# Latent attention in a transformer block: one row of 32 query blocks, scores and probabilities in fixed pairs of banks

## The diff under test

All 32 query blocks run as one row, numbered `m` across the heads. Banks 0 and 1 are set aside for scores, banks 2 and 3 for turned probabilities; each pair is read as one strip of 768, so a block has one maximum, one exponential with one sum, and one copy. Four banks are left for the projections and the output. Steps of the next head's projections stand at set places in each block, the keys of the head after it in the last one. The taps yield after every instruction, and each block has its number of them (`TAP_STEPS_BLOCK`); 45 taps now lie in the gate stage. Order within a block: transposes, the next block's scores, a projection step, the values, a second step.

```diff
+    def both(self, b, n):
+        return self.psum[:, b:b + 2, :].rearrange("p b t -> p (b t)")[:, 0:n]
...
-MLA_ORDER = "aapapapapapaap"
...
-TAP_STEPS = (0, 3, 4, 4, 2, 4, 4, 4)
-TAP_STEPS_GATES = 22
-TAP_STEPS_LEFT = DT * 11 - sum(TAP_STEPS) - TAP_STEPS_GATES
+TAP_STEPS = (0, 9, 12, 12, 6, 12, 12, 12)
+TAP_STEPS_GATES = 45
+TAP_STEPS_BLOCK = (5, 3, 4, 3)
...
+BLOCKS = 8 * NT
+SCORES, TURNED = 0, 2
+def mla_order(turned, scores, project, values, centre):
+    heads = [project(h) for h in range(8)]
+    run(heads[0])
+    next(heads[1])
+    scores(0)
+    for m in range(BLOCKS):
+        h, n = divmod(m, NT)
+        turned(m)
+        if m + 1 < BLOCKS:
+            scores(m + 1)
+        steps = [h + 1, h + 1] if n < 2 else [h + 1] if n == 2 else [h + 2]
+        for i, to in enumerate(steps):
+            if to < 8:
+                next(heads[to])
+            if not i:
+                values(m)
+        if m == BLOCKS - 2:
+            centre()
...
+    K.reserve(SCORES, SCORES + 1, TURNED, TURNED + 1)
+    def project(h):
         w = K.use(pe, ("c_ukv", h))
         for i, (c0, n) in enumerate(KEY_PARTS):
             feature(K, pe, ("kn", h, i), w, 0, kv, KV_TAGS, n=n, c0=c0, held=True)
+        yield
+        def values_of(k):
             for i in (k, k + 1):
                 token(K, pe, ("vt", h, i), w, P, P, kv, KV_TAGS, i * P, held=True)
+        K.give(("kn", h, 0), ("kn", h, 1))
+        values_of(0)
+        yield
+        K.give(("vt", h, 0), ("vt", h, 1))
+        values_of(2)
+        yield
+        K.give(("vt", h, 2), ("vt", h, 3))
+        q = K.use(pe, ("c_uq", h))
+        feature(K, pe, ("cqr", h), q, P, qa, ["qa"], held=True)
+        feature(K, pe, ("cqn", h), q, 0, qa, ["qa"], held=True)
+        K.spent(q, ("cqn", h))
+        yield
         K.give(("cqr", h))
         pe.wait_ge(*K.emptied(("cqr", h)))
         rotary(("rot", h), B["turning"][:, :])
+        yield
+        values_of(4)
+        K.spent(w, ("vt", h, KT3 - 1))
+        K.give(("cqn", h), ("vt", h, 4), ("vt", h, 5))
+        yield
+    def scores(m):
+        h, n = divmod(m, NT)
+        q, to = slice(n * P, (n + 1) * P), K.both(SCORES, KEYS)
+        kn_hi, kn_lo = (B["side"][h % 2][name] for name in ("kn_hi", "kn_lo"))
+        if m:
+            pe.wait_ge(*K.at("exponential", m - 1))
+        else:
+            pe.wait_ge(*K.unused(SCORES))
+            pe.wait_ge(*K.unused(SCORES + 1))
+        for i in range(2):
+            pe.wait_ge(*K.emptied(("kn", h, i)))
+        pe.wait_ge(*K.emptied(("cqn", h)))
+        pe.wait_ge(*K.emptied(("ckr", 0)))
+        pe.wait_ge(*K.at("keys_turned", 1))
+        pe.wait_ge(*K.at("queries_turned", h))
+        for c0, width in KEY_PARTS:
+            keys = slice(c0, c0 + width)
+            mm(to[:, keys], B["qn_hi"][:, q], kn_hi[:, keys], start=True, stop=False)
+            mm(to[:, keys], B["qn_hi"][:, q], kn_lo[:, keys], start=False, stop=False)
+            mm(to[:, keys], B["qn_lo"][:, q], kn_hi[:, keys], start=False, stop=False)
+            mm(to[:, keys], B["qr"][:, q], B["kr_hi"][:, keys], start=False, stop=False)
+            last = mm(to[:, keys], B["qr"][:, q], B["kr_lo"][:, keys], start=False, stop=True)
+        last.then_inc(*K.inc("scored", m))
+    def turned(m):
+        if m:
+            pe.wait_ge(*K.at("copied", m - 1))
+        else:
+            pe.wait_ge(*K.unused(TURNED))
+            pe.wait_ge(*K.unused(TURNED + 1))
+        pe.wait_ge(*K.at("divided", m))
+        to = K.both(TURNED, KEYS)
+        for k in range(KT3):
+            tile = slice(k * P, (k + 1) * P)
+            last = pe.e.transpose(to[:, tile], B["prob"][m % 2][:, tile], K.ident)
+        last.then_inc(*K.inc("turned", m))
+    def values(m):
+        h, n = divmod(m, NT)
+        vt = B["side"][h % 2]["vt"]
+        if n == 0:
+            K.take(("co", h))
+            pe.wait_ge(*K.vacant(("co", h)))
+        pe.wait_ge(*K.at("copied", m))
+        for k in range(KT3):
+            pe.wait_ge(*K.emptied(("vt", h, k)))
+        for k in range(KT3):
+            last = mm(K.bank(("co", h))[:, n * P:(n + 1) * P], vt[:, k, :], B["prob_t"][:, k, :], start=k == 0,
+                      stop=k == KT3 - 1)
+        if n < NT - 1:
+            last.then_inc(*K.inc("valued", m))
+        else:
+            last.then_inc(*K.fill(("co", h)))
+            K.give(("co", h))
...
+    def scores(m):
+        h, n = divmod(m, NT)
+        stat = B["st"][:, m % 2, :]
+        ve.wait_ge(*K.at("scored", m))
+        step(ve.e.tensor_reduce(stat[:, 0:1], K.both(SCORES, KEYS), AX_X, MAX))
+        ts(stat[:, 1:2], stat[:, 0:1], -ATTN_SCALE, None, MUL).then_inc(*K.inc("soft_max", m))
+        if n == NT - 1 and h < 7:
+            queries_low(h + 1)
+        ve.wait_ge(*K.at("exponential", m))
+        if m >= 2:
+            ve.wait_ge(*K.at("divided", m - 2))
+        ve.e.reciprocal(stat[:, 3:4], stat[:, 2:3]).then_inc(*K.inc("reciprocal", m))
+        if n == NT - 1 and h < 7:
+            rotary_low(h + 1)
+        for i in range(TAP_STEPS_BLOCK[n] if h < 7 else 8):
+            next(taps, None)
...
+    def scores(m):
+        h, n = divmod(m, NT)
+        pb, stat, last = B["prob"][m % 2], B["st"][:, m % 2, :], n == NT - 1 and h < 7
+        if last:
+            ac.wait_ge(*K.at("scored", m))
+            queries_high(h + 1)
+        ac.wait_ge(*K.at("soft_max", m))
+        if m >= 2:
+            ac.wait_ge(*K.at("turned", m - 2))
+        act(pb, K.both(SCORES, KEYS), ACT.Exp, bias=stat[:, 1:2], scale=ATTN_SCALE, accum_out=stat[:, 2:3]).then_inc(
+            *K.inc("exponential", m))
+        if last:
+            rotary_high(h + 1)
+        ac.wait_ge(*K.at("reciprocal", m))
+        act(pb, pb, ACT.Copy, scale=stat[:, 3:4]).then_inc(*K.inc("divided", m))
+    def turned(m):
+        h, n = divmod(m, NT)
+        ac.wait_ge(*K.at("turned", m))
+        if m:
+            ac.wait_ge(*(K.at("valued", m - 1) if n else K.filled(("co", h - 1))))
+        act(B["prob_t"][:, :, :].rearrange("p k t -> p (k t)"), K.both(TURNED, KEYS), ACT.Copy).then_inc(
+            *K.inc("copied", m))
```

More of the change, by code:

```diff
@@ L405, in give, with reserve, release, unused @@
             self.free.append(self.bank_of[key][0])
+    def reserve(self, *banks):
+        for b in banks:
+            self.free.remove(b)
+    def release(self, *banks):
+        self.free.extend(banks)
+    def unused(self, b):
+        return self.sem(f"bank{b}_emptied"), self.n_filled[b]
+    def both(self, b, n):
+        return self.psum[:, b:b + 2, :].rearrange("p b t -> p (b t)")[:, 0:n]
     def bank(self, key):
@@ L2996, in b3_tensor @@
     K.enter(pe, "early")
-    def project_head(h):
+    K.reserve(SCORES, SCORES + 1, TURNED, TURNED + 1)
+    def project(h):
         w = K.use(pe, ("c_ukv", h))
@@ L3001, in project_head @@
             feature(K, pe, ("kn", h, i), w, 0, kv, KV_TAGS, n=n, c0=c0, held=True)
-        before = [("kn", h, 0), ("kn", h, 1)]
         yield
-        for k in range(0, KT3, 2):
-            K.give(*before)
+        def values_of(k):
             for i in (k, k + 1):
                 token(K, pe, ("vt", h, i), w, P, P, kv, KV_TAGS, i * P, held=True)
[L3008 to L3016, removed]
+        K.give(("kn", h, 0), ("kn", h, 1))
[7 more added lines that the diff above has]
+        feature(K, pe, ("cqr", h), q, P, qa, ["qa"], held=True)
@@ L3017, in project_head @@
+        feature(K, pe, ("cqn", h), q, 0, qa, ["qa"], held=True)
+        K.spent(q, ("cqn", h))
+        yield
         K.give(("cqr", h))
-        yield
         pe.wait_ge(*K.emptied(("cqr", h)))
         rotary(("rot", h), B["turning"][:, :])
-        K.give(("cqn", h))
         yield
[L3024 to L3074, removed]
-        yield
[L3076 to L3083, removed]
@@ L3092, in centre @@
         K.give(("mean",))
-        yield
-    run(mla_order(project_head, attend, centre))
+    mla_order(turned, scores, project, values, centre)
+    K.release(SCORES, SCORES + 1, TURNED, TURNED + 1)
     K.leave(pe, "pe", "mla")
@@ L3165, in convolve @@
                 m.then_inc(*(K.inc("vector_step") if i != HALO else K.inc("convolved", t)))
-                if n % 3 == 0:
-                    yield
-            yield
+                yield
     taps = convolve()
@@ L3187, in b3_vector, with queries_low, rotary_low, project @@
         ve.wait_ge(*gates_stored(K, i))
-    def project_head(h):
+    def queries_low(h):
+        ve.wait_ge(*K.at("qn_high", h))
+        tt(B["qn_lo"][:, :], K.bank(("cqn", h)), B["qn_hi"][:, :].bitcast(F32), SUB).then_inc(*K.empty(("cqn", h)))
+    def rotary_low(h):
+        low = slice(QK_ROPE, 2 * QK_ROPE)
+        ve.wait_ge(*K.at("qr_high", h))
+        tt(B["qr"][low, :], B["turning"][low, :], B["qr"][low, :].bitcast(F32), SUB).then_inc(
+            *K.inc("queries_turned", h))
+    def project(h):
         b = B["side"][h % 2]
-        yield
-        yield
         for i, (c0, n) in enumerate(KEY_PARTS):
```

(97 more changed lines are left out.)

## The program it belongs to

```python
def mla_attend(q_nope, q_rope, k_nope, k_rope, v):
    s = (jnp.einsum('bqhd,bkhd->bhqk', q_nope, k_nope)
         + jnp.einsum('bqhr,bkr->bhqk', q_rope, k_rope))
    p = jax.nn.softmax(s.astype(jnp.float32) * ATTN_SCALE, axis=-1).astype(v.dtype)
    return jnp.einsum('bhqk,bkhd->bqhd', p, v)

# third_block, last layer
att_x = blocked_mla(qn_x, qr_x, k_nope, k_rope, v_all) @ w_o_mla[l]
y_conv_x = conformer_conv(conv_x, w_dw[l], b_dw[l], ln_g[l], ln_b[l], w_pw[l])
x = x + mx[2] * merge_branches(y_conv_x, att_x, gt_x, w_out[l])
```

## Where the time went without the edit

| what | value |
|---|---|
| time, median of 3 runs | 3865.11 us (3856.93 to 3869.02) |
| time of the profiled execution | 3857.81 us |
| span of the profiled execution | 3856.5 us |
| mean granted TensorE clock, share of full speed | 0.959 |
| TensorE busy | 3490.4 us (91%) |
| VectorE busy | 2325.6 us (60%) |
| ScalarE busy | 1538.5 us (40%) |
| 3040 to 3280 us, inside the attention: granted clock in windows of 40 us | 0.83 to 0.96 |

### One profiled run, no edit

How to read it: one execution, slowest core, us unless ns; L and a number is a source line. 1 busy time by engine, 2 the same in 40 slices (tenths; PEclk the granted TensorE clock), 3 DMA queues, 4 the chain that set the end, 5 groups by cost and what they waited for, 6 DMA issues and landing times.

```text
span 3856.5 us, 40721 instructions
## 1 busy us (share of the span) xinstructions
PE 3490.4 (91%) x16578; PEld 2863.4 (74%) x16578; DVE 2325.6 (60%) x3141; ACT 1538.5 (40%) x2169; POOL 488.4 (13%) x203
## 2 busy tenths in 40 slices
PE   6888899997899988999999989999799678899998
PEld 5777678876777776888786777887677667677886
DVE  5777755557687767775665237554559874433434
ACT  5665432225666653222344233223442344423222
POOL 0000000001222210000223420001233101230000
PEclk9999999998999998999999999999999889999999
DMA  3111122222223222332210224322223001322221
GB/s 132 55 55 44 55 77 99 98 79 88 83 89 97 89 82 99 133 129 98 83 55 22 88 87 171 144 106 78 81 77 130 31 18 41 120 88 88 98 88 65
DMA packets 58106, 331.88 MB, mean 86 GB/s; under 512 B 5840, under 2 KB 8064, under 8 KB 23104
## 3 DMA queue, kind: packets, MB, share of 16 engines
q1 hardware_dynamic: 57920, 329.28, 24.2%
HBM read 320.72 MB, written 8.53 MB: 85 GB/s over the span
## 4 chain that ended last, share of the span: by engine, by line
PE 70%; DVE 17%; ACT 10%; issue 2%; DVEq 0%; DMA 0%; POOL 0%; POOLq 0%; ACTq 0%; SPq 0%
PE banks L541 10%; PE banks L542 10%; PE banks L543 10%; PE banks L562 9%; PE banks L564 9%; PE banks L563 9%; DVE c_acc L3163 4%; ACT m_EW L302 2%; ACT w_hi L302 2%; ACT work L302 2%; DVE w_lo L520 1%; ACT L297 1%; DVE work L655 1%; PE banks L3068 1%; PE banks L893 1%
## 5 line engine op out<-in xcount | busy, mean ns | idle before, releaser
L562 PE MATMUL banks<-u_hi,w_hi 128*128 128x512 f32 x1664 | 658.0, 395 | 41.1 <-DVE u_lo L603 27.6
L302 ACT ACTIVATE w_hi<-stage 128x2048 fp32r<-128x2048 f32 (+4 forms) x268 | 487.0, 1819 | 484.4 <-PE banks L543 392.6
L563 PE MATMUL banks<-u_lo,w_hi 128*128 128x512 f32 x1664 | 654.3, 393 | 0.0
L564 PE MATMUL banks<-u_hi,w_lo 128*128 128x512 f32 x1664 | 654.1, 393 | 0.0
L520 DVE TENSOR_TENSOR w_lo<-stage,w_hi 128x2048 fp32r<-128x2048 f32 (+1 forms) x183 | 419.3, 2292 | 208.9 <-ACT w_hi L302 208.1
L520 POOL TENSOR_TENSOR w_lo<-stage,w_hi 128x2048 fp32r<-128x2048 f32 (+1 forms) x85 | 341.2, 4016 | 1585.6 <-ACT w_hi L302 1585.6
L541 PE MATMUL banks<-u_hi,w_hi 128*128 128x512 f32 (+1 forms) x1224 | 494.3, 404 | 15.2 <-DVE u_lo L603 11.9
L542 PE MATMUL banks<-u_lo,w_hi 128*128 128x512 f32 (+1 forms) x1224 | 481.9, 394 | 0.0
L543 PE MATMUL banks<-u_hi,w_lo 128*128 128x512 f32 (+1 forms) x1224 | 481.5, 393 | 0.0
L562 PEld LDWEIGHTS banks<-u_hi,w_hi 128*128 128x128 f32 x1664 | 317.0, 191 | 116.7 <-issue 51.0
L564 PEld LDWEIGHTS banks<-u_hi,w_lo 128*128 128x128 f32 x1664 | 316.3, 190 | 67.3
(11 more groups left out here) (393 smaller groups left out, 5800.0 us busy)
## 6 DMA issues: line engine op xcount, KB each, us to landing
stage<-weights SPq DMA_DIRECT2D x244, 1024.0 KB, 4.8
m_decayed<-running_sums SPq DMA_DIRECT2D x32, 512.0 KB, 5.2
ff_mod_w<-mod_weights SPq DMA_DIRECT2D x13, 1024.0 KB, 6.9
ffn_mod_w<-mod_weights SPq DMA_DIRECT2D x11, 1024.0 KB, 7.0
gates<-work SPq DMA_DIRECT2D x8, 512.0 KB, 4.6
stage<-weights SPq DMA_DIRECT2D x4, 768.0 KB, 4.2
stage<-weights SPq DMA_DIRECT2D x8, 384.0 KB, 3.2
stage<-weights SPq DMA_DIRECT2D x9, 256.0 KB, 3.2
```

Source lines behind the costliest of these rows:

```text
L302: return self.e.activation(out, in_, func, **more)
L562: pe.e.matmul(dst[j], hi, X.hi[:, k, :], start=k == 0, stop=False)
L563: pe.e.matmul(dst[j], hi, X.lo[:, k, :], start=False, stop=False)
L564: m = pe.e.matmul(dst[j], lo, X.hi[:, k, :], start=False, stop=k == w.kt - 1)
```

## Timing with the edit

The edit saved 0.95% of the run time.

The changed kernel takes 3826.48 us (median of 4 runs, 3824.22 to 3826.98) against 3862.39 us for the kernel before on the same chip: a ratio of 0.9905, with a 95% interval of 0.9888 to 0.9923. The profiled execution took 3824.22 us and its span is 3822.9 us, 33.6 us less than before.

A forecast was written before the change was run, and what follows sets the result against it. With no engine full in the attention, TensorE's waits (73.3 us) were taken to set the end; gains of 10, 12, 10 and 12 us, about 44 us together, gave 3821 us, range 3787 to 3848.

The forecast's parts named there:

- the sign: Whole kernel: the change makes it faster, chance 0.86; same 0.08, slower 0.06.
- a block would go from about 9 to about 8 us: Attention row: blocks of about 8 us where they took about 9.
- the first head's keys would be freed of the taps ahead of them: Attention start: ten to sixteen fewer taps on VectorE ahead of these keys return about 10 of 14.3 us.
- banks of their own would bring 12 of the 15.0 us: Attention transposes waiting for low keys: own banks for scores and turned probabilities, instead of a shared ring, return 12 us.
- Turning the next head's queries a block earlier: TensorE's wait for turned queries in the attention: turning them earlier returns 10 of 15.4 us.
- the sum: TensorE's attention waits of 73.3 us: gains of 10, 12, 10 and 12 us, together about 44 us.
- Merging maximum and exponential: Each attention block: one maximum and one exponential replace two each, returning 12 of 28.6 us.
- a ring of some 7 us a block: Each attention block: transposes, scores, maximum, exponential, reciprocal and division in turn take some 7 us, limiting the gain.
- The projections as the limit: Attention blocks: uneven projections, with a queries step longer than the gap and value tiles awaiting banks, keep blocks at about 8 us.
- The strongest way to the other side: Attention: five taps ahead of a maximum (4.2 us) cost 48 us over 32 blocks, ending near 3903 us; slower 0.06.

## Afterwards

### Why the prediction was right, and where its reasons were not

The forecast was 3821 us, the measured time is 3826.48 us, inside the range; the sign and the size were right. The main cause of the gain is that the new row of blocks is shorter in itself: with the convolution's taps left out of the attention in both kernels, the changed one takes 3789.0 us and the one before 3834.1 us, 45.0 us less. The largest part of that is the row running across heads: without the taps, letting each head's first scores wait for the last value products of the head before cost 34.2 us. The taps then take back 8.1 us: they cost the changed kernel 37.4 us and the one before 29.3 us. By the way these differences are taken, 45.0 - 8.1 = 36.9 us is the measured gain (35.9 us beside the other runs of the kernel before).

How the gain splits depends on the taps, though. With all taps in place, the changed kernel with the row cut at each head took 3828.36 us, still 36.3 us less than the kernel before beside it (3864.65 us): without taps its row is only 10.8 us shorter than the old one, but its taps cost 5.1 us where the old one's cost 29.3 us. So with the taps where they were, the row across heads won 34.2 us and lost 32.3 us of them to dearer taps; nearly the whole measured gain would have been there without it.

- That a block would go from about 9 to about 8 us was right: the distance from one head's end to the next is 33.6 us after and 36.2 us before, which is 8.4 and 9.05 us a block.
- That the first head's keys would be freed of the taps ahead of them was right as a mechanism: their wait fell from 14.3 to 3.0 us. But the step that booked it as 10 us of gain doesn't hold by itself. With the taps' new numbers alone in the kernel before, the wait fell to 5.7 us and the time stayed (3862.45 against 3866.66 us, ratio 0.9995 with an interval that holds 1): the taps moved behind the keys stand ahead of something else, and the row grew from 288 to 300 us.
- That banks of their own would bring 12 of the 15.0 us in which transposes waited for the low keys failed in the same way. With separate rings of banks, and the keys written out a step sooner, but nothing else, the kernel before took 3871.7 us against 3866.66 us; the transposes no longer waited for the low keys, but 5.7 us more for the division, and products for the value tiles 8.1 us for ScalarE.
- Turning the next head's queries a block earlier was counted as 10 of the 15.4 us of waiting ahead of the heads' first scores. That wait is gone, but what this is worth by itself was not shown: the kernels with the row cut at each head don't have it either, as their queries are still turned early.
- The largest effect without the taps is no term of the sum, which put it at nothing: that the next head's scores stand ahead of this head's last value products. Cutting the row there brought the waits of the transposes for ScalarE from 17.2 to 39.6 us and cost 34.2 us. With the taps in their places the cut cost only 2 us: it brings that gap back, and takes away the 17.3 us of waiting for the output's bank, and the taps there took less time beside GpSimd's work (109 of them 86.0 us, where 108 took 95.7 us).
- Merging maximum and exponential was counted as 12 us. With both split again the changed kernel took 3840.18 us, 11 to 14 us more: right. But the wait it was to be taken from hardly fell (28.6 to 27.0 us); it came in 17 pieces where it had 10.
- Why it would not be more was put down to a ring of some 7 us a block, with uneven projections that stretch it to 8. The 7 us were right: without the taps a block takes 27.9 / 4 = 7.0 us. The projections as the limit failed: with them unchanged and the same taps at 3, 6, 4 and 2 to a block, and not 5, 3, 4 and 3, the kernel took 3794.98 us, 31 to 34 us less, at 29.4 / 4 = 7.35 us a block. The limit was where the taps stand in VectorE's queue; up to 11.3 us of this gain may be that the moved taps ran less beside GpSimd's work.
- The strongest way to the other side, five taps ahead of a maximum holding up the ring, did happen. It did not decide the sign, as the kernel before paid 29.3 us for its taps too (those just ahead of the first keys included); of that the sum counted only some 10 us, at the first keys.

So the sum came out right in part by luck: of its four gains two brought nothing when made alone in the kernel before, one was not shown, and the merging alone measured as counted, while the largest effect and the dearer taps, which nearly cancel, were not in it. The waits of TensorE in this ring of dependences did not add: when one was taken away, the next in the ring took its place.

Left open: how the 10.8 us of the 45.0 that the cut doesn't explain are divided among the merging, the banks, the early queries and the order of the projections. The merging would cover them by its size, but it was measured with the taps in place. How much of the 34.2 us goes through the granted clock was not separated either. And what the row across heads is worth alone, in the kernel before, was not shown: that kernel took 3889.8 us, 25 us more than before; its order also put the rotation of the queries ahead of the last block's division, which is the likely reason, but this was not tested.

### What to carry to other kernels

In this ring through three engines, the cost of filler work (here the taps) hung on where it stood in an engine's queue: VectorE was busy only 69% of the row, and moving a head's 15 taps among its four blocks was worth 31 us, nearly as much as the whole change. Up to about a third of that may have come from taps that no longer ran beside GpSimd's work. Before adding up waits as gains, take the filler out of both versions: that shows what the ring is worth by itself, and the difference to the full kernel shows about what better places can still bring (37.4 us here, of which moving the taps won 31). With the taps, a part that is worth 34.2 us without them showed as 2 us. Look for idle time in front of each of the engine's ring operations; put filler where that idle time is, and less of it ahead of an operation that has none.

### What the runs showed that was not expected

Some taps take far longer than others. A tap's median is 752 ns, but one took 5.06 us, and all of the attention's that took over 1.6 us run beside a subtraction by which GpSimd makes the low part of a weight. The timeline of the kernel after shows the five taps of that block on VectorE, and what GpSimd did then (start, us, engine, line, operation):

```profile
3220.30 8.21 DVE L3190 SCALAR_TENSOR_TENSOR c_acc<-c_conv,vec,c_acc 128x512 f32<-128x512 f32 x5
```

```profile
3222.66 4.52 POOL L534 TENSOR_TENSOR w_lo<-stage,w_hi 128x2048 fp32r<-128x2048 f32 x1 [5.68 <-ACT w_hi L301]
```

The chain of waits has the slow tap at 3222.66 us too, with 5.08 us: it begins with GpSimd's subtraction and ends 0.56 us after it. Two taps of the chain around the fourth head's start, of 2.22 us from 3115.86 us and of 1.67 us from 3122.61 us, lie beside GpSimd's subtractions of 2.04 us (from 3115.49 us) and 1.81 us (from 3121.92 us), and end some 0.55 us after them. So GpSimd's low parts of the weights, which do not stand in the chain of waits there themselves, held up a tap about twice a head, most often ahead of a maximum. The Trainium skill, in SBUF — State Buffer, section "SBUF: two separate sides", says that VectorE with two SBUF inputs and a GpSimd operation that reads SBUF lock a shared pair of ports, and that the one that comes second is blocked for the whole instruction of the other. The trace agrees, with 5.08 us for a tap beside 4.52 us of GpSimd. What it costs in all is not shown, as no run took GpSimd's work away. A hint lies in the runs that moved the taps: from 3040 to 3290 us 108 taps took 95.7 us in the changed kernel, and 84.4 us with 3, 6, 4 and 2 of them to a block. With the row cut at each head 109 of them took 86.0 us.
